# Two light tiles of the last stage moved behind the first two key tiles of the band stage

## The chip, the cores and the metric

The kernel runs as one program on the 8 cores of one Trainium2 chip. Every core gets the whole weight matrix and its own share of the tokens; the cores exchange nothing. The metric is the device time in microseconds (us) of the slowest core, as a median over runs. One execution was also taken with the profiler; the trace used here is that of its slowest core, core 1.

## What is computed

The reference is one layer of a streaming encoder: `u = RMSNorm(x) @ W_in`, whose columns are divided among four mixers, each gated by its own `z`, and `x += W_out(concat(silu(z) * mixer(u)))`, then a last RMSNorm. The mixers are (A) band attention over the own chunk and the 8 before it, from the columns aq, ak, av, az; (B) an mLSTM from mq, mk, mv, mo, mz; (C) a short gated convolution, `cb * conv3(cc * cx)`, gated by cz; (D) an S5 state space with a GLU from su, gated by sz. A group of columns is 512 wide, so each name stands for four tiles of 128 columns: cb 0 to cb 3, and so on.

## The kernel before, in words

A core owns 128 prompt tokens and 16 streaming tokens, and recomputes what it needs of the past.

**Tiles.** *Heavy* tiles (su, mk, mv, ak, av) are needed for past tokens too and are computed in three products of split weights (`three_products`, L655 to L659): ScalarE rounds a half tile of weights to its high part (`high_w`, L1097 to L1103), GpSimd subtracts to get the low part (`low_w`, L556 to L559), and TensorE multiplies (`heavy_half`, L661). *Light* tiles are needed for the own tokens only: 16 plain matmuls of 144 or 146 columns (`light_half`, L633 to L641), evacuated from PSUM by ScalarE (`evac_light`, L1105).

**Stages on TensorE.** WITH_PAST (su, mk, mv); OWN_MID (aq, az); the band stage WITH_BAND (ak 0, av 0, ak 1, av 1, ... av 3); the last stage OWN_LAST (cb, cz, sz, mixed with the band attention, the streaming attention and the GLU); OUT (the product with W_out, L1037 to L1053). `BESIDE` (L46 to L48) names the light tiles that are multiplied beside a heavy tile: in the band stage cc i behind ak i and cx i between the halves of av i.

**The S5 part inside the band stage.** For each of four groups f, VectorE computes kernels (`s5_front`, L1626 to L1670, which ends with Wc at L1665), TensorE turns and multiplies them (`s5_kernels(f)`, L820 to L837, between the halves of av f; its transposes are L830), then `s5_inputs(f)` (L846), then VectorE scans (`s5_back(f)`, L1672) and TensorE makes the outputs (`s5_outputs(f)`, L849 to L860) behind ak f+1, or for f = 3 in the last stage. `s5_gelu(f)` (L1196) on ScalarE follows, with 8 small stores from ScalarE's DMA queue, and 8 small loads for the next group.

**Weights.** `wr` has 4 slots of half a tile (512 KB each). SP issues the loads in the order of `HALVES` (L65 to L77) and, before each, waits until the half four places earlier has been used (L423 to L428). Behind certain halves SP also issues other transfers, in the same order of instructions (L465 to L534), among them: the S5 inputs and the Toeplitz blocks (`toeplitz`, L449: it waits for VectorE, writes to DRAM and reads back); behind cz 0's second half it waits for the end of the band stage (`BAND_USED`, L510) and loads the attention bias `abias` and the convolution's constants; behind cb 1's second half the streaming keys `kT` and `sbias`; behind cz 1's second half the streaming values `vc`; behind sz 0's second half it waits for the stores of all four `s5_gelu` and loads `gl` (L523, L524).

**The last stage's order on TensorE** (L1011 to L1032): cb 0, cz 0, cb 1, cz 1, `s5_outputs(3)`, cb 2, `band_scores(0)`, cz 2, sz 0, `band_turn(0)`, first half of sz 1, `band_values(0)`, `stream_scores`, second half of sz 1, cb 3, `stream_turn` (L918, which waits for the streaming softmax of VectorE, `ss_p`, L1761), cz 3 with `stream_values` between its halves, `stream_out`, `glu_products`, sz 2, `band_scores(1)`, sz 3. The OUT stage follows.

**Where light results lie.** `slot_of` (L319): cb, cz and sz are in `u_last`, whose place is that of the band stage's x, so nothing can be written there before the band stage has ended. `xt` (L166) held tokens and then `dg`, the diagonal of the first stage's norm (L171).

**PSUM.** The products go round three banks of `G`; before a tile starts, TensorE waits until the segment three places earlier is evacuated (`bank_free`, L396).

Of the kernel before, what the change touches and what calls it, by code (L numbers as in the profile page):

```python
# [18 lines left out]
NO = OWN + DT  # L19
# [23 lines left out]
WITH_BAND = [(n, i) for i in range(4) for n in ("ak", "av")]  # L43
OWN_LAST = [("cb", 0), ("cz", 0), ("cb", 1), ("cz", 1), ("cb", 2), ("cz", 2), ("sz", 0), ("sz", 1), ("cb", 3), ("cz", 3), ("sz", 2), ("sz", 3)]
OUT = [("out", i) for i in range(KT)]
BESIDE = {("su", 3): (("mq", 0), ("mq", 1)), ("mk", 0): (("mq", 2), ("mo", 0)), ("mv", 0): (("mq", 3), ("mo", 1))}  # L46
BESIDE.update(zip(WITH_PAST[6:], [(t,) for t in (("mo", 2), ("mo", 3), ("mz", 0), ("mz", 1), ("mz", 2), ("mz", 3))]))
BESIDE.update(zip(WITH_BAND, [((n, i),) for i in range(4) for n in ("cc", "cx")]))  # L48


# [60 lines left out]
def encoder_program(nc, x_own, x_tok, x_0, x_1, x_2, w_all, w_gate, g_in, g_out, gate_cols, m_init, bias_p, bias_s,  # L111
# [16 lines left out]
    with top:  # L128
# [37 lines left out]
        xt = sb("xt", [128, 3, D // 2])  # L166
# [92 lines left out]
        ak = s5buf("ak", [128, 4, NB])  # L259
# [26 lines left out]
        band_area = area(AREA[1], AREA[2])  # L286
        u_last = band_area("u_last", [128, 12, NO])
        avn = band_area("avn", [128, 5, 128])
# [28 lines left out]
        Ro = end_area("Ro", [128, NO])  # L317

        def slot_of(tile):  # L319

            name, i = tile
            if name in ("mq", "mo", "mz"):
                return u_first[:, 4 * ("mq", "mo", "mz").index(name) + i, 0:NO]
            if name in ("cc", "cx"):
                return u_first[:, 8 * ("cc", "cx").index(name) + i]
            if name in ("aq", "az"):
                return u_mid[:, 4 * ("aq", "az").index(name) + i]
            return u_last[:, 4 * ("cb", "cz", "sz").index(name) + i]

# [92 lines left out]
        def _(sp):  # L422
# [39 lines left out]
            for half in HALVES:  # L462
# [25 lines left out]
                if here == ("az", 0, 1):  # L488
# [6 lines left out]
                    sp.dma_start(dD[:, :, :, :], s5_d).then_inc(s0_in, 16)  # L495
                if here in (("ak", 1, 1), ("ak", 2, 1), ("ak", 3, 1), ("cb", 0, 1)):
                    f = (("ak", 1, 1), ("ak", 2, 1), ("ak", 3, 1), ("cb", 0, 1)).index(here)
                    if f < 3:
                        sp.wait_ge(front_done, f + 1)
                        load_bc(f + 1)  # L500
                    toeplitz(f)
                if here == ("cc", 1, 1):
# [4 lines left out]
                    sp.dma_start(m_out, m_end[:, :]).then_inc(stored, 16)  # L507
                if here == ("cz", 0, 1):

                    sp.wait_ge(bank_full, BAND_USED)  # L510
                    sp.dma_start(abias[:, :, :], bias_of(0)).then_inc(ab_in, 16)
                    sp.dma_start(cw[:, :, :], conv_w).then_inc(cv_in, 16)
                    sp.dma_start(cbuf[:, :, :], conv_buf).then_inc(cv_in, 16)
                if here == ("cb", 1, 1):
                    sp.dma_start(kT[:, :, :], k_cache_t).then_inc(cache_in, 16)
                    sp.dma_start(sbias[:, :], bias_s).then_inc(cache_in, 16)
                if here == ("cz", 1, 1):
                    sp.dma_start(vc[:, :, :], v_cache.rearrange("(t p) n -> p t n", p=128)).then_inc(cache_in, 16)
# [110 lines left out]
        def _(pe):  # L629
# [17 lines left out]
            def light(tile, between=None):  # L647
                if tile == ("mq", 0):
                    pe.wait_ge(xs_done, 1)
                light_half(tile, 0)  # L650
                if between:
                    between()
                light_half(tile, 1)
# [356 lines left out]

            light(("cb", 0))  # L1011
            light(("cz", 0))
            light(("cb", 1))
            light(("cz", 1))
            s5_outputs(3)
            light(("cb", 2))
            band_scores(0)
            light(("cz", 2))
            light(("sz", 0))
# [4 lines left out]
            light_half(("sz", 1), 1)  # L1024
            light(("cb", 3))
            stream_turn()
# [54 lines left out]
        def _(act):  # L1081
# [23 lines left out]
            def evac_light(tile):  # L1105
                name = tile[0]
                act.wait_ge(light_done, LIGHT_HALF_AT[(tile, 1)] + 1)
                if tile == ("cc", 0):

                    act.wait_ge(my_done, 2)  # L1110
                func = {"mo": ACT.Sigmoid, "mz": ACT.Silu, "az": ACT.Silu, "cz": ACT.Silu, "sz": ACT.Silu}.get(name, ACT.Copy)
                width = NX if name in ("cc", "cx") else NO
                fn(slot_of(tile), G[:, FIRST_SEGMENT[tile] % 3, 0:width], func).then_inc(evac_done, 1)  # L1113
# [237 lines left out]

            for tile in OWN_LAST[:4]:
                evac_light(tile)
                if tile == ("cz", 0):
                    store_heavy(WITH_BAND[-1])
            s5_gelu(3)
            evac_light(("cb", 2))
            band_front(0)
            evac_light(("cz", 2))
            evac_light(("sz", 0))  # L1360
# [6 lines left out]
            evac_light(("sz", 1))  # L1367
            evac_light(("cb", 3))
            act.wait_ge(spt_mm, 1)
# [32 lines left out]
        def _(dve):  # L1402
# [326 lines left out]
            dve.wait_ge(qb_done, 1)  # L1729
            dve.wait_ge(evac_done, FIRST_SEGMENT[("cb", 0)])  # L1730
            for a in range(2):
# [181 lines left out]
```

## Time and profile before

| | us |
|---|---|
| median of 3 runs (792.63 to 793.62) | 793.27 |
| the profiled execution, its own time | 798.15 |
| span of its slowest core (core 1) in the trace | 795.9 |
| spans of the 8 cores | 783.0 to 795.9 |
| TensorE busy on core 1 | 740.8 |

Times in the rows are counted from the first instruction of core 1. A row of a timeline gives start, duration, engine, line, what it writes and reads, how many instructions were merged, and in brackets how long the engine sat idle before it and what ended that. A queue is written with a q behind the engine: SPq, ACTq.

### The profile page before, as it was taken

How to read it: one execution, taken by the hardware profiler on the slowest of the kernel's cores; microseconds unless marked ns; L12 is line 12 of the kernel's file. 1: busy time of each engine (PE TensorE's matmuls, PEld its weight loads, DVE VectorE, ACT ScalarE, POOL GpSimd, SP SyncE). 2: the span in 40 equal slices, each digit the busy share in tenths (PEclk: the TensorE clock that was granted, in tenths of full speed). 3: DMA queues.
4: the chain of work that ended last, by engine and by line, in shares of the span. 5: the costliest groups of instructions: out<-in, count | busy, mean ns of one | idle time of the engine just before them, and what ended most of it. 6: DMA issues, size and time to landing. Idle time of an engine off the chain costs nothing.

```text
span 795.9 us, 12494 instructions; the slowest of 8 cores (783.0 to 795.9 us)
## 1 busy us (share of the span) xinstructions
PE 740.8 (93%) x5350; PEld 714.0 (90%) x5350; DVE 281.8 (35%) x643; ACT 201.1 (25%) x360; POOL 166.9 (21%) x155
## 2 busy tenths in 40 slices
PE   6999959989999999999999969599999977999995
PEld 6889959989999999999998969599998976898994
DVE  4810542006000000000122959869697602124202
ACT  4867313112120120110123102011120113342122
POOL 1001433221222231230102305113131174000011
PEclk8999989999999999999999989898999999999998
DMA  8995952441413222230775316544735699597694
GB/s 248 304 295 174 224 166 74 139 132 55 133 30 105 80 62 71 80 105 2 189 214 165 123 25 199 120 119 103 147 138 129 175 272 246 172 264 231 187 237 139
DMA packets 50682, 120.87 MB, mean 152 GB/s; under 512 B 12932, under 2 KB 22404, under 8 KB 50084
## 3 DMA queue, kind: packets, MB, share of 16 engines
q1 hardware_dynamic: 38580, 110.79, 48.5%
q10 hardware_dynamic: 12048, 9.29, 4.8%
q8 instruction: 42, 0.69, 0.4%
q14 instruction: 12, 0.10, 0.0%
HBM read 112.70 MB, written 9.38 MB: 153 GB/s over the span
## 4 chain that ended last, share of the span: by engine, by line
PE 63%; DMA 15%; DVE 14%; SPq 3%; ACT 2%; issue 1%; ACTq 1%; DVEq 0%
PE G L640 15%; PE G L657 11%; PE G L658 11%; PE G L659 11%; DMA wr<-w_all 7%; PE G L1051 7%; DMA xt<-x_tok 3%; DMA xs<-x_tok 3%; SPq L434 2%; DMA su_scratch<-su_ev 2%; DVE VT L1694 1%; DVE w L1649 1%; DVE E L1650 1%; DMA s_gelu<-T 1%; PE X L846 1%
## 5 line engine op out<-in xcount | busy, mean ns | idle before, releaser
L657 PE MATMUL G<-xhi,wparts 128*128 128x400 f32 (+2 forms) x832 | 270.0, 325 | 8.0 <-ACT su_ev L1126 8.0
L659 PE MATMUL G<-xhi,wparts 128*128 128x400 f32 (+2 forms) x832 | 266.3, 320 | 0.0
L658 PE MATMUL G<-xlo,wparts 128*128 128x400 f32 (+2 forms) x832 | 266.3, 320 | 0.0
L640 PE MATMUL G<-xs,wr 128*128 128x144 f32 (+1 forms) x1280 | 176.0, 297 | 14.0 <-DMA wr<-w_all 13.8
L640 PEld LDWEIGHTS G<-xs,wr 128*128 128x128 f32 x1280 | 169.3, 197 | 18.4 <-DMA wr<-w_all 15.7
L657 PEld LDWEIGHTS G<-xhi,wparts 128*128 128x128 f32 x832 | 158.1, 190 | 12.7 <-issue 9.4
L658 PEld LDWEIGHTS G<-xlo,wparts 128*128 128x128 f32 x832 | 158.1, 190 | 0.1
L659 PEld LDWEIGHTS G<-xhi,wparts 128*128 128x128 f32 x832 | 157.7, 190 | 0.0
L559 POOL TENSOR_TENSOR wparts<-wr,wparts 128x1024 fp32r<-128x1024 f32 x36 | 87.2, 2421 | 266.5 <-ACT wparts L1103 266.5
L1103 ACT ACTIVATE wparts<-wr 128x1024 fp32r<-128x1024 f32 x40 | 42.4, 1060 | 139.0 <-PE G L659 119.5
L1568 DVE COPY CT<-X 128x129 f32<-128x129 f32 x4 | 1.2, 293 | 184.5 <-PE X L766 184.5
L1051 PE MATMUL G<-u_last,wr 128*128 128x144 f32 x256 | 36.6, 286 | 0.0
L1051 PEld LDWEIGHTS G<-u_last,wr 128*128 128x128 f32 x256 | 33.5, 190 | 0.0
L1422 DVE SCALAR_TENSOR_TENSOR xlo<-xraw,gcol,xhi 128x384 fp32r<-128x384 f32 (+2 forms) x48 | 24.4, 576 | 9.4 <-ACT xhi L1088 9.4
L1140 ACT ACTIVATE past<-G 128x256 f32<-128x256 f32 (+1 forms) x24 | 10.1, 419 | 63.7 <-PE G L659 63.7
L1088 ACT ACTIVATE xhi<-xraw,gcol 128x384 fp32r<-128x384 f32 (+2 forms) x48 | 24.0, 576 | 8.3 <-DMA xraw<-x 5.5
L573 POOL TENSOR_TENSOR av<-av,Rb 128x656 f32<-128x656 f32 x4 | 6.4, 1599 | 82.2 <-ACT av L1145 82.2
L573 POOL TENSOR_TENSOR kv_own<-kv_own,Rb 128x144 f32<-128x144 f32 x8 | 3.9, 492 | 92.1 <-ACT past L1140 92.1
L1113 ACT ACTIVATE u_first<-G 128x144 f32<-128x144 f32 (+1 forms) x20 | 5.8, 291 | 59.4 <-PE G L640 43.2
L830 PE MATMUL X<-ident,Vt 128*128 128x128 f32 x32 | 6.1, 352 | 15.6 <-DVE Wc L1665 15.6
L1051 PE MATMUL G<-u_mid,wr 128*128 128x144 f32 x128 | 18.6, 288 | 1.5 <-DMA wr<-w_all 1.5
L619 POOL TENSOR_TENSOR osq<-osq 128x144 f32<-128x144 f32 x5 | 2.5, 491 | 83.6 <-ACT osq L1393 83.6
(359 smaller groups left out, 742.4 us busy)
## 6 DMA issues: line engine op xcount, KB each, us to landing
wr<-w_all SPq DMA_DIRECT2D x152, 512.0 KB, 5.7
xt<-x_tok SPq DMA_DIRECT2D x9, 512.0 KB, 11.3
xraw<-x SPq DMA_DIRECT2D x4, 800.0 KB, 19.4
xraw<-x SPq DMA_DIRECT2D x8, 384.0 KB, 11.5
xs<-x_tok SPq DMA_DIRECT2D x5, 512.0 KB, 11.8
su_scratch<-su_ev ACTq DMA_DIRECT2D x4, 520.0 KB, 2.8
u<-su_scratch ACTq DMA_DIRECT2D x32, 65.0 KB, 4.1
xraw<-x SPq DMA_DIRECT2D x4, 512.0 KB, 13.8
```

Source lines behind the costliest of these rows:

```text
L434: sp.dma_start(xraw[r][:, here], x_past[r][:, here, :]).then_inc(x_in[r][n], 16)
L559: g.tensor_tensor(wlo[:, kh], raw((tile, kh)), whi[:, kh].bitcast(F), SUB).then_inc(lo_done, 1)
L573: last = g.tensor_tensor(a, a, roots, MUL)
L640: last = mm(G[:, s % 3, 0:width], raw((tile, kh))[:, k % 8], xs[:, k, NX - width:NX], start=(k == 0), stop=(k == KT - 1))
L657: mm(o, whi[:, kh, k % 8], xhi[r][:, k], start=(k == 0), stop=False)
L658: mm(o, whi[:, kh, k % 8], xlo[r][:, k], start=False, stop=False)
L659: return mm(o, wlo[:, kh, k % 8], xhi[r][:, k], start=False, stop=(k == KT - 1))
L1051: last = mm(G[:, s % 3, NO * n:NO * n + NO], raw((tile, kh))[:, k % 8], y_tile(OUT_ROWS[k]), start=(k == 8 * halves[0]), stop=(k == 8 * ha ...
L1088: fn(xhi[r][:, k], xraw[r][:, k], ACT.Copy, scale=gcol[:, k:k + 1]).then_inc(x_hi, 1)
L1103: fn(whi[:, kh], raw((tile, kh)), ACT.Copy).then_inc(hi_done, 1)
L1140: fn(past[:, p0:p1], src, ACT.Copy, scale=scale).then_inc(evac_done, 1)
L1422: stt(xlo[r][:, k], xraw[r][:, k], gcol[:, k:k + 1], xhi[r][:, k].bitcast(F), MUL, SUB).then_inc(x_low, 1)
```

## The change

cb 0 and cz 0 leave the last stage. cb 0 is multiplied behind cc 0, after ak 0, and cz 0 behind cc 1, after ak 1. All eight cb and cz results lie in `u_conv`, which is the front of `xt`; `u_last` keeps only sz. In the last stage the other light tiles move up: three tiles (cb 1, cz 1, cb 2) stand ahead of `s5_outputs(3)` instead of four, cz 2 takes the place of cb 2, cb 3 that of cz 2, and no tile stands any more between sz 1 and `stream_turn`. SP's other transfers keep roughly their places among the loads; those that hung on cb 0, cz 0, cb 1 and cz 1 hang on cb 1, cz 1 and cb 2.

```diff
-OWN_LAST = [("cb", 0), ("cz", 0), ("cb", 1), ("cz", 1), ("cb", 2), ("cz", 2), ("sz", 0), ("sz", 1), ("cb", 3), ("cz", 3), ("sz", 2), ("sz", 3)]
+OWN_LAST = [("cb", 1), ("cz", 1), ("cb", 2), ("cz", 2), ("cb", 3), ("sz", 0), ("sz", 1), ("cz", 3), ("sz", 2), ("sz", 3)]
...
+BESIDE[("ak", 0)] += (("cb", 0),)
+BESIDE[("ak", 1)] += (("cz", 0),)
...
-        u_last = band_area("u_last", [128, 12, NO])
+        u_last = band_area("u_last", [128, 4, NO])
...
+        u_conv = xt.rearrange("p a n -> p (a n)")[:, 0:8 * NO].rearrange("p (a n) -> p a n", a=8)
...
-            return u_last[:, 4 * ("cb", "cz", "sz").index(name) + i]
+            if name in ("cb", "cz"):
+                return u_conv[:, 4 * ("cb", "cz").index(name) + i]
+            return u_last[:, i]
...
-                if here in (("ak", 1, 1), ("ak", 2, 1), ("ak", 3, 1), ("cb", 0, 1)):
+                if here in (("ak", 1, 1), ("ak", 2, 1), ("ak", 3, 1), ("cb", 1, 0)):
...
-                if here == ("cz", 0, 1):
+                if here == ("cz", 1, 0):
                     sp.wait_ge(bank_full, BAND_USED)
                     sp.dma_start(abias[:, :, :], bias_of(0)).then_inc(ab_in, 16)
...
-                if here == ("cb", 1, 1):
+                if here == ("cz", 1, 1):
                     sp.dma_start(kT[:, :, :], k_cache_t).then_inc(cache_in, 16)
                     sp.dma_start(sbias[:, :], bias_s).then_inc(cache_in, 16)
-                if here == ("cz", 1, 1):
+                if here == ("cb", 2, 1):
                     sp.dma_start(vc[:, :, :], v_cache.rearrange("(t p) n -> p t n", p=128)).then_inc(cache_in, 16)
...
-            light(("cb", 0))
-            light(("cz", 0))
             light(("cb", 1))
             light(("cz", 1))
+            light(("cb", 2))
             s5_outputs(3)
-            light(("cb", 2))
+            light(("cz", 2))
             band_scores(0)
-            light(("cz", 2))
+            light(("cb", 3))
             light(("sz", 0))
             band_turn(0)
             light_half(("sz", 1), 0)
             band_values(0)
             stream_scores()
             light_half(("sz", 1), 1)
-            light(("cb", 3))
             stream_turn()
...
-            for tile in OWN_LAST[:4]:
+            for tile in OWN_LAST[:3]:
                 evac_light(tile)
-                if tile == ("cz", 0):
+                if tile == ("cb", 1):
                     store_heavy(WITH_BAND[-1])
             s5_gelu(3)
-            evac_light(("cb", 2))
+            evac_light(("cz", 2))
             band_front(0)
-            evac_light(("cz", 2))
+            evac_light(("cb", 3))
             evac_light(("sz", 0))
...
             evac_light(("sz", 1))
-            evac_light(("cb", 3))
...
-            dve.wait_ge(evac_done, FIRST_SEGMENT[("cb", 0)])
+            dve.wait_ge(evac_done, FIRST_SEGMENT[("cb", 1)])
```

## Rows read from the trace of the kernel before

**Rows 1.** The page, busy time by engine: busy us, share of the span, instructions.
```profile
PE 740.8 (93%) x5350; PEld 714.0 (90%) x5350; DVE 281.8 (35%) x643; ACT 201.1 (25%) x360; POOL 166.9 (21%) x155
```
**Rows 2.** Timeline of TensorE in the band stage: the S5 kernels' first matmuls.
```profile
464.38 1.97 PE L830 MATMUL X<-ident,Vt 128*128 128x128 f32 x8 [5.99 <-DVE Wc L1665]
...
516.08 1.97 PE L830 MATMUL X<-ident,Vt 128*128 128x128 f32 x8 [7.96 <-DVE Wc L1665]
...
565.08 1.03 PE L830 MATMUL X<-ident,Vt 128*128 128x128 f32 x8
...
612.78 1.10 PE L830 MATMUL X<-ident,Vt 128*128 128x128 f32 x8 [1.63 <-DVE Wc L1665]
```
**Rows 3.** Timeline of TensorE in the last stage: light tiles and the S5 outputs.
```profile
645.34 5.86 PE L640 MATMUL G<-xs,wr 128*128 128x144 f32 x32 [3.83 <-DMA wr<-w_all]
651.03 0.53 PE L857 MATMUL X<-XS,Wc 128*128 128x36 f32 x4
...
674.91 3.03 PE L640 MATMUL G<-xs,wr 128*128 128x144 f32 x16 [4.14 <-DMA wr<-w_all]
...
681.98 6.15 PE L640 MATMUL G<-xs,wr 128*128 128x144 f32 x48
```
**Rows 4.** Timeline of TensorE: cc 0 and cc 1 in the band stage.
```profile
443.05 4.15 PE L640 MATMUL G<-xs,wr 128*128 128x146 f32 x32
...
494.99 5.90 PE L640 MATMUL G<-xs,wr 128*128 128x146 f32 x32
```
**Rows 5.** DMA view, one weight load each: issued at 445.23, then at 498.92.
```profile
wr<-w_all SPq DMA_DIRECT2D x1, 512.0 KB, 4.0
...
wr<-w_all SPq DMA_DIRECT2D x1, 512.0 KB, 6.7
```
**Rows 6.** Windows: stretch, length, busy us (instructions) by engine, PEclk, DMA share, GB/s.
```profile
464.38:468.00 3.62, 3.62 (x43) 2.90 (x44) 0.44 (x2) 1.09 (x2) 0.00 (x0) 0.51 0.16 36
500.63:508.12 7.49, 7.49 (x51) 7.16 (x49) 7.01 (x15) 0.29 (x1) 0.00 (x0) 1.00 0.99 242
516.08:519.00 2.92, 2.92 (x40) 2.22 (x40) 0.00 (x0) 0.91 (x2) 0.00 (x0) 0.50 0.19 44
628.00:651.03 23.03, 17.71 (x128) 17.28 (x128) 4.83 (x21) 2.85 (x6) 13.26 (x33) 0.93 0.92 273
```
**Rows 7.** Timelines of VectorE and GpSimd, end of the second group's kernels.
```profile
510.08 2.78 DVE L1661 TENSOR_TENSOR w<-PW,BC 128x576 f32<-128x576 f32 x1
...
515.27 0.76 DVE L1665 TENSOR_TENSOR Wc<-Wc,w 128x576 f32<-128x576 f32 x1
...
509.35 2.89 POOL L559 TENSOR_TENSOR wparts<-wr,wparts 128x1024 fp32r<-128x1024 f32 x1 [13.10 <-ACT wparts L1103]
```
**Rows 8.** Timeline of SP's queue around the end of the band stage.
```profile
622.49 0.82 SPq L428 DMA_DIRECT2D wr<-w_all  x2
628.02 0.39 SPq L511 DMA_DIRECT2D abias<-bias_p  x1
...
629.99 2.29 SPq L428 DMA_DIRECT2D wr<-w_all  x2
...
633.90 2.29 SPq L428 DMA_DIRECT2D wr<-w_all  x2
```
**Rows 9.** DMA view: loads issued at 629.99 (cb 1) and 635.87 (cz 1), and vc at 636.24.
```profile
wr<-w_all SPq DMA_DIRECT2D x1, 512.0 KB, 5.3
...
wr<-w_all SPq DMA_DIRECT2D x1, 512.0 KB, 12.2
...
vc<-v_cache SPq DMA_DIRECT2D x1, 1024.0 KB, 15.3
```
**Rows 10.** The chain of waits, between the GELU and the weights of sz 1.
```profile
660.24 8.30 DMA s_gelu<-T
...
668.98 5.89 DMA wr<-w_all
```
**Rows 11.** Timeline of VectorE: the last step of the streaming softmax.
```profile
684.68 0.49 DVE L1761 TENSOR_SCALAR sS<-sS,sst 128x528 f32<-128x528 f32 x1
```

More of the change, by code:

```diff
@@ L495, in _ @@
                     sp.dma_start(dD[:, :, :, :], s5_d).then_inc(s0_in, 16)
-                if here in (("ak", 1, 1), ("ak", 2, 1), ("ak", 3, 1), ("cb", 0, 1)):
-                    f = (("ak", 1, 1), ("ak", 2, 1), ("ak", 3, 1), ("cb", 0, 1)).index(here)
+                if here in (("ak", 1, 1), ("ak", 2, 1), ("ak", 3, 1), ("cb", 1, 0)):
+                    f = (("ak", 1, 1), ("ak", 2, 1), ("ak", 3, 1), ("cb", 1, 0)).index(here)
                     if f < 3:
```

## The prediction

> **What bounds the kernel now.** I read the page first, then TensorE's timeline from the band stage to the output product, then the windows, the DMA view and SP's timeline of the two stages that the change touches. TensorE is busy for 93% of the span [rows 1], so time is won only where it sits idle or runs at half clock. Two places matter here.
>
> In the band stage TensorE waits for VectorE, which computes the S5 kernels: 5.99 us ahead of the first group's transposes, 7.96 us ahead of the second's, nothing ahead of the third's, 1.63 us ahead of the fourth's [rows 2]. No weight load ends these waits. After the two long ones the clock is low: 0.51 of full from 464.38 to 468.00 and 0.50 from 516.08 to 519.00 [rows 6], which is the 1.2 GHz level, and the same eight transposes take 1.97 us there, against 1.03 and 1.10 us after no wait and after 1.63 us [rows 2].
>
> In the last stage TensorE waits for weights: 3.83 us ahead of cz 1's second half, 4.14 us ahead of sz 1 [rows 3]. From 628.00, when the band stage ends, to 651.03, when `s5_outputs(3)` starts, the DMA engines are 92% busy and move 273 GB/s [rows 6].
>
> So the change carries light matmuls, with their 2 x 1 MB of weights, from a stretch that lacks transfers to one that lacks TensorE work. The sum of TensorE work stays.
>
> **The change part by part.**
>
> *cb 0 in the band stage.* A light tile takes about 4.1 us of TensorE (cc 0: 4.15) [rows 4]; that fits into the 5.99. Its first half's weights are asked for as early as those of ak 1 are now. The second half's load is issued when cc 0's first half has been used, at 445.23; the load issued then now landed after 4.0 us [rows 5], at 449.2, about when TensorE gets to it (443.05 + 4.15 + 2.05). If it took the other row's 6.7 us, it would cost 2.7 us, of which 1.9 are still cover. VectorE's first kernels don't depend on it and end where they did, at 464.38. Cost taken: 0; the idle time falls to 1.9 us. It lies nearest to the fourth group's 1.63 us, which left the clock at full, so I take full clock from 464.38: the 3.62 us at 0.51 shrink by 1.8. Bounds: 0 (the clock still falls) and 1.8.
>
> *cz 0 in the band stage.* It stands between cc 1 and av 1. Its second half's load is issued when cc 1's first half has been used, at 498.92 in the present clock; SP has nothing else queued ahead of it, but ScalarE's queue is then sending the small S5 loads and stores. The load issued at 498.92 took 6.7 us [rows 5]. With the 1.8 from above: issued 497.1, landed 503.8. TensorE has finished cc 1 at 500.63 - 1.8 = 498.8 and cz 0's first half at 500.9, so it waits 2.9 us. Then half a tile (2.05) and the first half of av 1 (7.49) [rows 6]: TensorE reaches the second group's kernels at 513.3. ScalarE loads its table for Silu once more for cz 0; it then waits for av 1 anyway. Had the weights come after 4.0 us, 510.6.
>
> VectorE's side: its second kernels follow from the first `s5_inputs`, so they come 1.8 earlier: 516.05 - 1.8 = 514.2. One multiply among them took 2.78 us while its equal took 0.76, and it overlaps GpSimd's subtraction at 509.35 to 512.24 [rows 7]. That subtraction prepares ak 2 and waits for the first half of av 1; in the changed kernel it starts after 513.3, so the multiply should lose its 2.0 us and VectorE be done at 512.2. TensorE is then the later one and the group starts at 513.3, which is 2.8 earlier than 516.08. The Trainium skill (SBUF — State Buffer, the part on its two separate sides) says that a GpSimd operation and a VectorE operation with two SBUF inputs lock each other out for a whole instruction; by that rule the 2.0 us go; if the row had another cause, 514.2 would decide and the sum be 0.9 us smaller.
>
> The wait left there is short, so the 2.92 us at 0.50 become about 1.6: 1.3 more. Band stage together: **4.1 us** earlier at its end. Bounds: 0 (both low clocks stay, VectorE no earlier) and 5.2 (weights early: 512.2, and 1.3). The later groups pass it on, since at 565.08 both engines arrive together and at 612.78 VectorE is late by 1.63 [rows 2], and both come from the second group.
>
> *The last stage up to `s5_outputs(3)`.* Now four tiles stand ahead of it, then three. But the wait for the band stage's end, which SP makes ahead of `abias`, moves half a tile forward: of the weights, four halves are loaded ahead of it now (two of them at 622.49, `abias` at 628.02) [rows 8], three after the change. Counted in the present times: cz 1's second half is issued where cb 1's first is now, at 629.99, which landed after 5.3 us [rows 8, 9], at 635.3; TensorE is there at 634.0 and waits 1.3. Behind it come `kT` and `sbias`, then cb 2, where cz 1 is now. cz 1's second half landed at 635.87 + 12.2 = 648.1 [rows 9]; in the new order one half (512 KB) less lies ahead, which at 273 GB/s [rows 6] is 1.9 us: 646.2. With half a tile behind it, and about a microsecond for a low clock after such a wait (32 matmuls took 5.86 instead of 4.1 after the 3.83) [rows 3], `s5_outputs(3)` starts at 649.0 instead of 651.03: **2.0 us**. Bounds: cb 2 lands with `vc`, whose transfer ended at 651.5 [rows 9]: 2.6 later than now; no wait but the 1.3: three tiles and 1.3 are 13.6 us, 9.4 earlier. The rows of cz 1 have the nearest order of transfers, so I stay by them.
>
> *From there to sz 1.* Three light tiles, before and after. The end is set by a chain that starts at `s5_outputs(3)`: its GELU, the eight stores (the last lands 8.30 us after its issue), `gl`, and only then sz 1's load, 5.89 us [rows 10], which SP holds back behind them. TensorE ends with 4.14 us of waiting there [rows 3], which covers a table load more on ScalarE. The chain moves with its start; gain and loss 0. If the stores met more transfers, their 8.30 us would grow; if fewer, at most those 4.14 us are to be won.
>
> *cb 3 no longer ahead of `stream_turn`.* From 681.98 three halves take 6.15 us [rows 3]; the softmax that `stream_turn` needs ends at 684.68 + 0.49 = 685.17 [rows 11], under that cover. With one half (2.05) TensorE is there at 684.0 and waits 1.1: **2.9 us** won instead of 4.1. Bounds 2.0 (ScalarE's steps a little later) and 4.1.
>
> *Without cost:* the place of the results (the operands have the same shapes), and the convolution on GpSimd, whose inputs come no later. The output stage moves as a whole.
>
> Sum: 4.1 + 2.0 + 2.9 = 9.0 us. The rows are those of one execution of 798.15 us with a span of 795.9; it is 4.9 above the median of the runs, 2.2 of it outside the span. I take the difference from the median: 793.27 - 9.0 = **784.3 us**.
>
> **The rivals.**
>
> *Half of it (chance 0.18).* The last stage is held by its transfers, and `s5_outputs(3)` starts no earlier; in the band stage only one low clock goes. 1.8 + 0 + 2.9 = 4.7: 788.6. For it: the 92% of DMA time. Against: half a tile less is to be moved ahead of sz 1.
>
> *More (0.08).* Transfers don't order themselves as now and cb 2 comes early: 6 us instead of 2.0: 780.3.
>
> *No change (0.06).* The tiles are not hidden, the change doesn't do what it says: cz 0's weights come so late that the second group starts at 521, and the band stage loses the 4.9 us that the last stage wins: 793.3. Its load would have to land at 511.5, 14.4 us after its issue, against 6.7 us in the slower of the like rows [rows 5].
>
> *Slower (0.08).* With three halves instead of four in store at the band stage's end, cb 2's loads share the engines with `kT`, `sbias` and `vc`, and everything behind `s5_outputs(3)` is late. It decides from the point where the 7.0 us won elsewhere are eaten: cb 2 landing at about 655. If it landed at 657, `s5_outputs(3)` would start 9 us late: 793.27 - 4.1 - 2.9 + 9 = 795.3. For it: `vc`, issued 0.4 us behind cz 1, was under way at the same time. Against: even that ended at 651.5 [rows 9].
>
> **How the numbers follow.** The forecast has 0.60. The range reaches from 779.8 (band 5.2, last stage 5.4, 2.9) to 790.5 (neither clock nor S5 outputs win, only the 2.9): it takes in the forecast, half of it, and most of the larger gain; no change and slower, 0.14, are left out. Faster by over 0.2% (1.6 us, about what a measurement of this kernel tells from no change): 0.60 + 0.18 + 0.08 = 0.86; same 0.06; slower 0.08.
>
> **What would show it.** In the changed trace: the first two waits of [rows 2] at about 1.9 and 1 us or less, with transposes of about 1.1 us; a wait for weights of about 3 us within cz 0; the VectorE multiply at 0.76; the band stage ending near 624; a wait of some 8 us in all for weights among cz 1 and cb 2, `s5_outputs(3)` 21 us behind the band stage's end; a new wait of about 1 us at `stream_turn`, for VectorE. I am wrong if the transposes still take 1.97 us, if `s5_outputs(3)` stands 23 us or more behind the band stage, or if the output stage is longer.

## The result and the profile after

The changed kernel takes 787.35 us (median of 19 runs) where the kernel before took 797.02 in the same job; the ratio is 0.9896, 95% interval 0.9874 to 0.9918. The prediction's 784.3 against 793.27 is a ratio of 0.9887. The profiled execution took 788.54 us; its slowest core is core 7, with a span of 786.3.

The sum came out, but in part by luck: the band stage gave 3.2 us in one execution and lost 1.4 in another where 4.1 were forecast, and the stage from `s5_outputs(3)` to `band_values(0)` gave 3.7 and 4.8 where nothing was. The eight cores of the profiled execution differ by up to 18 us in their spans, so stages are compared as medians over all eight, with the lowest and highest core behind them. "S5 group" stands for the first transposes of a group's kernels, "output product" for the first matmul of the OUT stage. In one experiment, the last, the four cores of one die ran at a granted clock of 0.81 for stretches of up to 15 us, so its stage lengths are those of the other four.

```
stage, us (lowest to highest core)         before              after               after, a second execution   forecast
first to second S5 group                   52.2 (51.5-52.7)    49.9 (48.0-54.8)    51.3 (48.0-54.5)
second S5 group to the band stage's end    112.1 (111.8-112.7) 110.6 (110.0-115.0) 114.8 (110.4-116.6)
  both together                            164.3               161.1               165.7                       -4.1
band stage's end to s5_outputs(3)          22.9 (19.8-25.6)    20.1 (18.0-23.0)    20.3 (17.6-25.6)            -2.0
s5_outputs(3) to band_values(0)            28.8 (25.9-34.1)    25.1 (21.7-27.4)    24.0 (21.0-26.7)             0
band_values(0) to stream_turn              9.6                 6.5                 6.5                         -2.9
stream_turn to the output product          19.9                20.0                20.0                         0
output product to the end                  86.2                86.8                86.4                         0
```

The start of the first group did not move: it lies between 450 and 464 us on the eight cores of either kernel (medians 457.2 and 456.5), so the 5 us between its row below and that in [rows 2] are a difference between two cores.

The four S5 groups on TensorE's timeline, core 7, with the second half of cz 0 between the first two (answers to [rows 2, 4]):

```profile
459.06 1.75 PE L836 MATMUL X<-ident,Vt 128*128 128x128 f32 x8 [2.04 <-DVE Wc L1668]
...
502.20 4.21 PE L646 MATMUL G<-xs,wr 128*128 128x144 f32 x16 [4.76 <-DMA wr<-w_all]
...
513.84 1.03 PE L836 MATMUL X<-ident,Vt 128*128 128x128 f32 x8
...
563.27 1.97 PE L836 MATMUL X<-ident,Vt 128*128 128x128 f32 x8 [5.03 <-DVE Wc L1668]
...
613.43 1.09 PE L836 MATMUL X<-ident,Vt 128*128 128x128 f32 x8 [1.60 <-DVE Wc L1668]
```

The first two waits shrank as meant, 5.99 to 2.04 and 7.96 to nothing. In their place stand 4.76 us for cz 0's weights and 5.03 ahead of the third group, which had no wait in [rows 2] and at most 1.64 on the other cores of the kernel before. Windows of the same core (columns as in [rows 6]): behind the first, second and third group, and from the band stage's end to `band_values(0)`.

```profile
459.06:461.80 2.74, 2.73 (x41) 2.02 (x41) 0.00 (x0) 0.95 (x2) 0.00 (x0) 0.55 0.23 54
513.84:516.50 2.66, 2.66 (x49) 2.29 (x48) 0.49 (x2) 2.03 (x3) 1.27 (x1) 1.00 0.35 132
563.27:567.00 3.73, 3.73 (x43) 3.02 (x44) 0.49 (x2) 1.08 (x2) 0.00 (x0) 0.50 0.16 35
...
628.67:673.71 45.04, 36.15 (x264) 34.37 (x263) 9.20 (x27) 12.82 (x22) 26.34 (x67) 0.92 0.89 283
```

The low clock behind the second group went on every core. Behind the first it stayed on three of eight (0.54 to 0.55; 1.00 on the others), after waits of 2.04 to 2.05 us; of the others three had waits of 1.97 to 2.04 as well, two of 1.10 and 1.45. Behind the third it is new, on the three cores with the 5.03.

VectorE and GpSimd on the same core (answers to [rows 7]): one multiply of the first, second and third group's kernels each, and GpSimd's subtractions that run beside the first and the third.

```profile
454.63 2.79 DVE L1666 TENSOR_TENSOR Wc<-PW,BC 128x576 f32<-128x576 f32 x1
...
504.66 0.76 DVE L1664 TENSOR_TENSOR w<-PW,BC 128x576 f32<-128x576 f32 x1
...
559.62 2.81 DVE L1667 TENSOR_TENSOR w<-PW,BC 128x576 f32<-128x576 f32 x1
...
454.27 2.54 POOL L565 TENSOR_TENSOR wparts<-wr,wparts 128x1024 fp32r<-128x1024 f32 x1 [11.80 <-ACT wparts L1107]
...
559.47 2.34 POOL L565 TENSOR_TENSOR wparts<-wr,wparts 128x1024 fp32r<-128x1024 f32 x1 [11.44 <-ACT wparts L1107]
```

The clash of [rows 7], a VectorE multiply drawn out to 2.8 us beside a subtraction of GpSimd, left the second group (0.76) and came back in the third (2.81, beside a subtraction that begins 0.15 us ahead of it). In the first group either kernel has one (2.74 us before, 2.79 after).

The last stage on TensorE's timeline, core 7 (answers to [rows 3]): cb 2, `s5_outputs(3)`, the first half of sz 1, `stream_turn`.

```profile
644.37 7.17 PE L646 MATMUL G<-xs,wr 128*128 128x144 f32 x32 [5.35 <-DMA wr<-w_all]
651.37 0.53 PE L863 MATMUL X<-XS,Wc 128*128 128x36 f32 x4
...
671.55 2.23 PE L646 MATMUL G<-xs,wr 128*128 128x144 f32 x16 [1.57 <-DMA wr<-w_all]
...
680.24 0.66 PE L927 MATMUL X<-ident,sS 128*128 128x128 f32 x4 [1.02 <-DVE sS L1764]
```

The new wait at `stream_turn` is 1.02 us on all eight cores. The chain of waits between the GELU and sz 1 (answers to [rows 10], where the stores took 8.30):

```profile
658.72 5.23 DMA s_gelu<-T
...
664.39 7.12 DMA wr<-w_all
```

And SP's queue: `w_glu` (1 MB) is now asked for 12 us ahead of `s5_outputs(3)`; in the kernel before it was asked for at 651.60, with it.

```profile
639.41 0.85 SPq L526 DMA_DIRECT2D wg<-w_glu  x1
```

### The profile page after: what moved, and what is told of

Same layout as the page of the kernel before. It is cut to its first block, busy times and chain, and to the rows that moved or that the text cites. A ratio compares the mean times of both kernels' runs of the same rounds, so it can differ in the third digit from the quotient of the medians.

```text
span 786.3 us, 12497 instructions; the slowest of 8 cores (768.4 to 786.3 us)
## 1 busy us (share of the span) xinstructions
PE 738.1 (94%) x5350; PEld 711.5 (90%) x5350; DVE 280.7 (36%) x643; ACT 204.5 (26%) x363; POOL 165.3 (21%) x155
## 4 chain that ended last, share of the span: by engine, by line
PE 63%; DMA 15%; DVE 14%; SPq 3%; ACT 2%; issue 1%; ACTq 0%; DVEq 0%
PE G L646 14%; PE G L663 11%; PE G L665 11%; PE G L664 11%; DMA wr<-w_all 7%; PE G L1055 7%; DMA xt<-x_tok 3%; DMA xs<-x_tok 3%; SPq L440 1%; DVE E L1653 1%; DMA su_scratch<-su_ev 1%; DVE w L1652 1%; PE X L852 1%; SPq L434 1%; DVE E L1654 1%
## 5 line engine op out<-in xcount | busy, mean ns | idle before, releaser
L1055 PE MATMUL G<-u_first,wr 128*128 128x144 f32 x128 | 18.7, 289 | 0.0
L1743 DVE SCALAR_TENSOR_TENSOR aS<-X,abias 128x1024 f32<-128x1024 f32 x4 | 4.9, 1224 | 38.5 <-PE X L889 26.9
L708 PE MATMUL X<-xhi,gx 128*16 128x384 f32 (+2 forms) x48 | 15.8, 330 | 2.9 <-POOL gx L585 2.9
## 6 DMA issues: line engine op xcount, KB each, us to landing
xraw<-x SPq DMA_DIRECT2D x4, 512.0 KB, 12.9
```

Source lines behind the costliest of these rows:

```text
L708: last = mm(GX[r], gx[:, k], part[r][:, k], start=(k == 0 and n == 0), stop=(k == KT - 1 and n == 1))
L1055: last = mm(G[:, s % 3, NO * n:NO * n + NO], raw((tile, kh))[:, k % 8], y_tile(OUT_ROWS[k]), start=(k == 8 * halves[0]), stop=(k == 8 * ha ...
```

## The experiments

Each ran beside the kernel before on one chip; ratios are to that kernel, with their 95% interval. The intervals are some 0.3% either way, so most verdicts rest on stage lengths. What these repeat to, the table above shows: last-stage medians of the changed kernel lie within 1.1 us of each other, those of the band stage within 5.

**1. Only cb 0 moved.**

```diff
-BESIDE[("ak", 1)] += (("cz", 0),)
...
+OWN_LAST = [("cz", 0), ("cb", 1), ("cz", 1), ("cb", 2), ("cz", 2), ("sz", 0), ("sz", 1), ("cb", 3), ("cz", 3), ("sz", 2), ("sz", 3)]
```

> Only cb 0 is moved; cz 0 stays the first tile of the last stage, and all that follows keeps the order of the kernel before (cb 3 between sz 1 and stream_turn, w_glu loaded when s5_outputs(3) starts). Stage lengths are medians over the 8 cores; kernel before and changed kernel stand in brackets. Theory, each stage has its own cause: the wait ahead of the first S5 group 2.0 us, from there to the second group 50.4 us [52.2, 49.9] because only the clock is won, a wait of about 8 us ahead of the second group as before; band stage's end to s5_outputs(3) 20.1 us [22.9, 20.1], since three tiles stand there as in the changed kernel; s5_outputs(3) to band_values(0) 28.8 us [28.8, 25.1], because w_glu again travels with the GELU stores; band_values(0) to stream_turn 9.6 us [9.6, 6.6]. Together about 4.6 us under the kernel before, ratio 0.994. Rival for the third stage: it became shorter because one light tile less stood ahead of it; then 25.1 us here too and a ratio of 0.990.

Ratio 0.9931 (0.9909 to 0.9954). First wait 1.9 to 2.1 us; first to second group 50.8, with the second wait at 8.0 to 9.7. Up to `s5_outputs(3)` 21.3, then 26.4, then 9.3. The third stage lies between theory (28.8) and rival (25.1): the place of `w_glu` alone does not decide it.

**2. Only cz 0 moved.**

```diff
-BESIDE[("ak", 0)] += (("cb", 0),)
...
+OWN_LAST = [("cb", 0), ("cb", 1), ("cz", 1), ("cb", 2), ("cz", 2), ("sz", 0), ("sz", 1), ("cb", 3), ("cz", 3), ("sz", 2), ("sz", 3)]
```

> Only cz 0 is moved; cb 0 stays the first tile of the last stage, whose order is otherwise that of the kernel before. (GpSimd's convolution also waits for cb, which costs nothing.) Theory: the wait ahead of the first S5 group stays at 6.0 us and the clock behind it at 0.5; the second half of cz 0 waits 1 to 6 us for its weights, as in the changed kernel; the multiply of VectorE takes 0.76 us instead of 2.78, so from the first to the second group 50.2 us [before 52.2, changed 49.9], and the clock behind the second group gives 1.3 us more. Last stage as with cb 0 alone: 20.1, 28.8 and 9.6 us. Together about 6 us under the kernel before, ratio 0.9925. Rival: VectorE's time to the second group is not changed by cz 0 (the clash moves with it): 52.2 us with cz 0 in the wait, ratio 0.9965.

Ratio 0.9948 (0.9916 to 0.9980). The first wait stayed at 5.99; cz 0's second half waited 0.4 to 2.9. First to second group 51.4: between the two again. Three cores have a wait of 5.0 to 5.3 ahead of the third group; in experiment 1 no core has it. They are the cores with the shortest waits within cz 0 (0.4, 1.2 and 1.5 us), so late weights are not what brings it. The last stage has experiment 1's order, and took 20.6, 28.3 and 9.6: from the band stage's end to `band_values(0)` 49.4 and 46.4 for the same order, so 3 us is what such a median can miss by between two kernels.

**3. cb 3 put back as cover ahead of `stream_turn`.**

```diff
-            light(("cb", 3))
             light(("sz", 0))
...
             light_half(("sz", 1), 1)
+            light(("cb", 3))
             stream_turn()
```

> The changed kernel with cb 3 put back between sz 1 and stream_turn, so that two tiles, not three, stand between s5_outputs(3) and sz 1. Theory, the chain GELU, stores, gl, load of sz 1 sets the time: s5_outputs(3) to band_values(0) stays at 25.1 us, TensorE waits about 4 us more ahead of sz 1, and band_values(0) to stream_turn is 9.6 us again instead of 6.6; together 3 us slower than the changed kernel, ratio to the kernel before 0.9935. Rival, TensorE's work sets it: 21.0 us and 9.6 us, about 1 us faster than the changed kernel, ratio 0.988.

Ratio 0.9894 (0.9852 to 0.9936); the stages follow the rival, TensorE's work. `s5_outputs(3)` to `band_values(0)` fell to 20.1 us, `band_values(0)` to `stream_turn` rose to 9.3; together 29.4 against 31.6 in the changed kernel. So the 3.0 us at `stream_turn` are not won: the tile costs about as much where it went. On most cores TensorE no longer waits there for weights but for the band softmax, as on core 5's timeline:

```profile
665.28 2.40 PE L898 MATMUL X<-ident,aS 128*128 128x128 f32 x10 [2.52 <-DVE aS L1750]
```

**4. The kernel before with `w_glu` asked for one tile sooner.**

```diff
-                if here == ("cz", 2, 1):
+                if here == ("cb", 2, 1):
                     sp.dma_start(wg[:, :, :], w_glu).then_inc(glu_in, 16)
```

> The kernel before with one edit: w_glu (1 MB) and b_glu are asked for behind cb 2's second half instead of behind cz 2's, one light tile ahead of s5_outputs(3), as in the changed kernel. Theory: what the changed kernel won between s5_outputs(3) and sz 1 is this; the last of the eight GELU stores lands 5.2 to 6.4 us after its issue instead of 7 to 8.3, and s5_outputs(3) to band_values(0) takes 25 to 26 us instead of 28.8; to s5_outputs(3) nothing changes (22.9 us) or up to 1 us is lost. Ratio 0.996 to 0.9975. Rival: the stores were quicker for another reason (fewer loads under way at all): 28.8 us, ratio 1.000.

The stage did what the theory said: `s5_outputs(3)` to `band_values(0)` 25.7 us instead of 28.8, up to `s5_outputs(3)` 22.9 as before; the last store landed 14.7 us behind `s5_outputs(3)` instead of 16.9 (13.7 in the changed kernel). The ratio, 0.9996 (0.9961 to 1.0031), does not show the 3 us; it could just hold them.

**5. Four halves in store at the band stage's end.**

```diff
-                if here == ("cz", 1, 0):
+                if here == ("cz", 1, 1):
                     sp.wait_ge(bank_full, BAND_USED)
                     sp.dma_start(abias[:, :, :], bias_of(0)).then_inc(ab_in, 16)
```

> The changed kernel, but SP's wait for the band stage's end, with abias and the convolution's constants, stands behind cz 1's second half instead of its first: four halves are asked for ahead of the wait again, as in the kernel before. Stage lengths are medians over the 8 cores. Theory, the transfers in front of cb 2 set s5_outputs(3): cz 1's second half is under way 2 to 5 us earlier, its wait of 0.7 to 3 us goes, and cb 2 lands up to 1.9 us earlier (512 KB at 273 GB/s less in front of it after the band stage's end): band stage's end to s5_outputs(3) 18.2 us instead of 20.1, the rest unchanged, ratio to the kernel before 0.987. Rival: kT and sbias in front of cb 2 keep it where it is, 20.1 us, ratio 0.9896.

Ratio 0.9911 (0.9878 to 0.9945), 19.7 us to `s5_outputs(3)`: the rival. cz 1's waits are under 0.9 us, but cb 2's grew to 3.6 to 6.5. What stands in front of cb 2 as a whole counts, not the order in it.

**6. The streaming keys later.**

```diff
-                if here == ("cz", 1, 1):
+                if here == ("cz", 2, 1):
                     sp.dma_start(kT[:, :, :], k_cache_t).then_inc(cache_in, 16)
...
-                if here == ("cb", 2, 1):
+                if here == ("cb", 3, 1):
                     sp.dma_start(vc[:, :, :], v_cache.rearrange("(t p) n -> p t n", p=128)).then_inc(cache_in, 16)
```

> The changed kernel with the streaming keys later: kT and sbias (1.3 MB) are asked for behind cz 2's second half instead of cz 1's, vc (1 MB) behind cb 3's second half instead of cb 2's. Theory, cb 2 queues behind kT and sbias: it lands about 4.7 us earlier (1.3 MB at 273 GB/s), TensorE's wait for it (2.5 to 5.4 us on the cores of the changed kernel) falls under 1 us, and band stage's end to s5_outputs(3) is 16 to 17 us instead of 20.1; but kT and vc now travel with the GELU stores, whose last lands later than 13.7 us behind s5_outputs(3), so that s5_outputs(3) to band_values(0) grows from 25.1 to 27 to 29 us. Together from 2 us faster than the changed kernel to level with it, ratio 0.987 to 0.990. Rival: not the keys but cz 1's late second half is what TensorE waits for; then 19 us or more to s5_outputs(3).

To `s5_outputs(3)` 15.1 us instead of 20.1, the theory's 5; then 31.0 instead of 25.1. Together 45.9 against 45.2 in the changed kernel; ratio 0.9910 (0.9876 to 0.9943). Core 4's timeline shows one wait at cz 1's second half, and the other now behind `s5_outputs(3)`, at sz 0:

```profile
639.06 7.82 PE L646 MATMUL G<-xs,wr 128*128 128x144 f32 x48 [2.21 <-DMA wr<-w_all]
646.72 0.53 PE L863 MATMUL X<-XS,Wc 128*128 128x36 f32 x4
...
667.34 7.21 PE L646 MATMUL G<-xs,wr 128*128 128x144 f32 x32 [3.27 <-DMA wr<-w_all]
```

Order inside the stretch moved the wait and did not remove it.

**7. ScalarE's 16 small transfers behind cz 0.**

```diff
+                for tile in between:
+                    evac_light(tile)
                 if f < 3:
                     load_u8(f + 1)
...
-                    s5_gelu(i - 1)
-                evac_lights(tile)
+                    s5_gelu(i - 1, BESIDE[tile] if i == 1 else ())
+                if tile != ("ak", 1):
+                    evac_lights(tile)
```

> The changed kernel, but behind ak 1 ScalarE evacuates cc 1 and cz 0 before it issues the 8 loads for the second S5 group and the 8 GELU stores of the first, so that these 16 small transfers no longer run beside the load of cz 0's second half. Theory: they are what delays that load; it lands 4 to 5 us after its issue on every core instead of 4 to 9, TensorE's wait within cz 0 (1.2 to 6.0 us) falls under 1.5 us everywhere, the second S5 group starts 48.0 to 48.5 us behind the first on every core (48.0 to 54.8 in the changed kernel), and the wait of 5.0 us ahead of the third group on the late cores goes. Slowest cores 4 to 6 us earlier, ratio 0.984 to 0.988. Rival: the load is late for another reason (weights of ak and av, the store of ak): waits and stage lengths as in the changed kernel, ratio 0.9896.

First to second group 48.5 us (48.0 to 49.6) on the eight cores, waits within cz 0 of 0 to 2.3 us: the theory; its landing time is a little longer than foreseen (5.9 us on core 0). The wait ahead of the third group is left on two cores; the changed kernel has it on three and on five. Ratio 0.9891 (0.9855 to 0.9926): the interval holds the theory's 0.988 and the rival's 0.9896. Core 0's timeline, cz 0's second half and the second group:

```profile
499.81 3.22 PE L646 MATMUL G<-xs,wr 128*128 128x144 f32 x16 [1.87 <-DMA wr<-w_all]
510.72 1.03 PE L836 MATMUL X<-ident,Vt 128*128 128x128 f32 x8
```

The Trainium skill (DMA: Bandwidth & Descriptors, "Issuing engines are not separate DMA queues") says that transfers started by different engines run on the same 16 DMA engines and interleave; the trace agrees. On core 7 of the changed kernel ScalarE's 8 loads and 8 stores ran beside SP's load, which landed after 8.8 us; on core 0 here they came behind it, and it landed after 5.9.

**8. `gl` behind sz 1.**

```diff
-                if here == ("sz", 0, 1):
+                if here == ("sz", 1, 1):
                     sp.wait_ge(gelu_out, 4 * LC * 16)
```

> The changed kernel, but SP's wait for the GELU stores and the load of gl stand behind sz 1's second half instead of sz 0's, so that sz 1's weights are asked for without waiting for the stores. Theory, the chain GELU, stores, gl, load of sz 1 sets the time to sz 1 in the kernel before (s5_outputs(3) to band_values(0) 28.8 us) and in the changed one (25.1 us): freed of it, sz 1's first half lands before TensorE gets to it and the stretch takes the 20.6 us of its work (17.4 to band_turn(0), 3.2 behind it); 4.5 us faster than the changed kernel, ratio 0.984. Rival, the bytes set it, not the chain: sz 1's loads run beside the stores and land about 21 us behind s5_outputs(3) as now, 24 to 25 us, ratio 0.989.

22.6 us, half way between theory (20.6) and rival (24 to 25). Sz 1 was asked for 11.7 us behind `s5_outputs(3)` instead of 14.2, and landed 20.2 behind it instead of 21.3: the chain is one limit, the DMA engines the next. Ratio 0.9913 (0.9881 to 0.9945).

**9. Three transfers asked for by need.**

```diff
-                if here == ("cz", 1, 1):
+                if here == ("cz", 2, 1):
                     sp.dma_start(kT[:, :, :], k_cache_t).then_inc(cache_in, 16)
...
-                if here == ("cb", 2, 1):
+                if here == ("sz", 1, 1):
                     sp.dma_start(vc[:, :, :], v_cache.rearrange("(t p) n -> p t n", p=128)).then_inc(cache_in, 16)
-                if here == ("cz", 2, 1):
+                if here == ("cz", 3, 1):
                     sp.dma_start(wg[:, :, :], w_glu).then_inc(glu_in, 16)
...
-                if here == ("sz", 0, 1):
+                if here == ("cz", 3, 1):
                     sp.wait_ge(gelu_out, 4 * LC * 16)
```

> The changed kernel with three transfers asked for nearer to their use: kT and sbias (1.3 MB) behind cz 2's second half, vc (1 MB) behind sz 1's, w_glu (1 MB) and gl, with SP's wait for the GELU stores, behind cz 3's. Theory, from the band stage's end to sz 1 the bytes that are asked for set the time (45.2 us from the band stage's end to band_values(0) in the changed kernel): 2 MB less in that stretch are 7.3 us at 273 GB/s, 38 us, with 15 to 16 us to s5_outputs(3); the two stages behind it have room, so stream_turn to the output product stays at 20 us and the output stage at 87. 7 us faster than the changed kernel, ratio 0.981. Rival, the chain through the GELU stores sets it, bytes or not: 15 us to s5_outputs(3), then about 23, also 38 us; told apart by where TensorE waits, for sz 0 and sz 1 or not at all. Second rival: the 2 MB are missed later, cz 3 and sz 2 wait for their weights, and the total stays at 0.9896.

From the band stage's end to `band_values(0)` 39.0 us instead of 45.2 (38 foreseen), 15.9 of them to `s5_outputs(3)`; `stream_turn` to the output product stays at 20.0, the output stage at 86.6, but on seven cores `stream_scores` now waits 0.6 to 2.6 us for vc (`band_values(0)` to `stream_turn` 7.3 instead of 6.5). Ratio 0.9856 (0.9820 to 0.9893), short of the theory's 0.981; the slowest cores are those with the late cz 0. The first rival, the chain alone, falls: TensorE still waits for sz 1 (1.3 to 3.1 us on five cores), although nothing holds its load back any more.

**10. Both together, and 11. the changed kernel once more.** The edits of 7 and 9.

> The same three transfers moved, and ScalarE's order behind ak 1 as in the run with the quiet load (cc 1 and cz 0 evacuated ahead of the 16 small S5 transfers). Theory: both gains add, since they lie in different stages: first to second S5 group 48.0 to 49.6 us on every core, band stage's end to band_values(0) 38 us, ratio 0.978 to 0.981. Rival: they don't add, because an earlier second group only waits for VectorE at the third: as without the quiet load.

> The changed kernel once more, unchanged, to see how far stage lengths repeat: first to second S5 group 48 to 55 us depending on the core, band stage's end to s5_outputs(3) 20 us, from there to band_values(0) 25 us, to stream_turn 6.5 us; ratio 0.9896 within 0.003.

The two edits together: 776.76 us, ratio 0.9779 (0.9750 to 0.9807); the changed kernel beside it: 788.00 us, 0.9915 (0.9887 to 0.9944). This version beats both kernels. The gains add: the two band rows of the table come to 159.4 us together, the last stage to 39.1. Windows of core 0: the band stage's end to `band_values(0)`, to the output product, to the end.

```profile
618.51:660.67 42.16, 37.43 (x265) 35.88 (x263) 9.26 (x27) 12.93 (x22) 26.35 (x67) 0.88 0.90 236
660.67:687.40 26.73, 25.10 (x245) 22.47 (x245) 5.85 (x10) 12.31 (x21) 0.98 (x2) 1.00 0.86 266
687.40:775.10 87.70, 77.28 (x642) 73.49 (x640) 23.36 (x41) 23.59 (x50) 6.82 (x11) 0.97 0.66 207
```

Against the changed kernel's window above, 9.9 MB instead of 12.7 pass in the stretch (GB/s times its length). What left it passes in the next one, at a DMA share of 0.86.

**12. The kernel before, transfers by need, no tile moved.** The edits of 9 at the matching places.

```diff
-                if here == ("cb", 1, 1):
+                if here == ("cb", 2, 1):
                     sp.dma_start(kT[:, :, :], k_cache_t).then_inc(cache_in, 16)
...
-                if here == ("cz", 1, 1):
+                if here == ("sz", 1, 1):
                     sp.dma_start(vc[:, :, :], v_cache.rearrange("(t p) n -> p t n", p=128)).then_inc(cache_in, 16)
-                if here == ("cz", 2, 1):
+                if here == ("cz", 3, 1):
                     sp.dma_start(wg[:, :, :], w_glu).then_inc(glu_in, 16)
...
-                if here == ("sz", 0, 1):
+                if here == ("cz", 3, 1):
                     sp.wait_ge(gelu_out, 4 * LC * 16)
```

> The kernel before, no tile moved, with the same three transfers asked for nearer to their use: kT and sbias behind cb 2's second half, vc behind sz 1's, w_glu, gl and SP's wait for the GELU stores behind cz 3's. Theory, the last stage up to sz 1 is bound by the bytes asked for in it, and the moved tiles only took 2 MB out of it: without moving them the stretch from the band stage's end to band_values(0) falls from 52.6 us to about 43, that is 18 to s5_outputs(3), four tiles with short waits, and 24 to 25 from there; the band stage keeps its 52.2 us from the first to the second group, band_values(0) to stream_turn its 9.6. 9 to 10 us faster than the kernel before, ratio 0.988, level with the changed kernel. Rival, in the kernel before the moved tiles' work is in the way as well: 47 us or more, ratio 0.993 or worse.

The stretch took 41.7 us (39.4 to 44.8) instead of 51.6 on the same four cores of the kernel before: 16.4 to `s5_outputs(3)`, then 25.4. The theory's 43 in the stage, and the rival's 47 falls. On core 7 four light tiles run without a wait, where [rows 3] show 3.83 us within them:

```profile
615.75 16.31 PE L640 MATMUL G<-xs,wr 128*128 128x144 f32 x128
```

and its window has TensorE busy for 37.58 of 39.46 us:

```profile
615.93:655.39 39.46, 37.58 (x297) 36.04 (x296) 9.22 (x27) 12.06 (x22) 25.12 (x64) 0.98 0.90 262
```

The ratio, 0.9956 (0.9891 to 1.0020), leaves out the theory's 0.988: the 10 us of the stage do not show in the kernel's time, whose slowest cores lay on the other die, and its interval is too wide to rank it against the moved tiles. Part was given back: `stream_scores` waits up to 2.1 us for vc, and the output stage is 1.3 us longer (87.5).

## Why the prediction was right and wrong

The total came from terms that erred in opposite directions, so that it came out is luck in part.

*cb 0 in the band stage.* The tile is free: the wait left is 2.0 (1.9 forecast; 1.1 and 1.5 on two cores). The step "so I take full clock from 464.38" held on five cores of eight and not on the slowest.

*cz 0 in the band stage.* Its weights were late by 1.2 to 6.0 us (2.9 forecast), the clash left the second group, its low clock went. The step that failed is **"The later groups pass it on, since at 565.08 both engines arrive together"**. In the seven executions here whose band stage is the changed kernel's (56 cores), 28 cores wait about 5 us ahead of the third group (5.03 on core 7 above). On all 28 one VectorE operation ahead of it takes over 2 us, and on none of the other 28. These 28 need 165.9 us from the first group to the band stage's end, the others 160.0; the median of all 56 is 164.6, that of the 24 cores of three kernels with the old band stage 163.7. So the band stage won nothing on the median where 4.1 were forecast. The Trainium skill (SBUF — State Buffer, on its two separate sides) says that a GpSimd operation and such a VectorE operation lock each other out for a whole instruction; the trace agrees, 2.81 against 0.76 us. The prediction used that to let the clash vanish from the second group, and did not ask where else the two could meet.

What goes with it, core by core, is the clock under one light tile, cc 2, which TensorE multiplies behind `s5_outputs(1)`. In the fourteen executions here (112 cores), 35 cores have the wait of 5 us, and on all 35 the 32 matmuls of cc 2 take 4.24 us; on the 77 others they take 5.56 to 7.16. In the kernel before it is 5.90 to 7.11 on all eight cores. Core 7 of the changed kernel, cc 2 and the next subtraction of GpSimd, and core 2, with VectorE's last step for the group between them (the granted clock during cc 2 is 1.00 and 0.71):

```profile
546.79 4.24 PE L646 MATMUL G<-xs,wr 128*128 128x146 f32 x32
...
559.47 2.34 POOL L565 TENSOR_TENSOR wparts<-wr,wparts 128x1024 fp32r<-128x1024 f32 x1 [11.44 <-ACT wparts L1107]
```

```profile
543.03 5.90 PE L646 MATMUL G<-xs,wr 128*128 128x146 f32 x32
...
556.65 0.76 DVE L1668 TENSOR_TENSOR Wc<-Wc,w 128x576 f32<-128x576 f32 x1
...
557.40 2.37 POOL L565 TENSOR_TENSOR wparts<-wr,wparts 128x1024 fp32r<-128x1024 f32 x1 [13.12 <-ACT wparts L1107]
```

The second group starts at 513.84 on core 7 and at 510.11 on core 2. Counted from there, TensorE ends av 2's first half 1.7 us sooner on core 7, the subtraction that hangs on it starts 1.7 us sooner, and VectorE is still multiplying; on core 2 VectorE has just done. So, as far as these cores show, a low clock in the kernel before kept the clash out of the third group, and "both engines arrive together" took that low clock for granted. One core of experiment 12, where no tile is moved, bears this out: there cc 2 takes 4.24 us, and the clash and the 5.03 us are back. No run sets this clock on purpose, and why it stays up on some cores is open. Late weights alone do not decide it: the waits within cz 0 are 1.7 to 6.4 us on the 28 cores and 0.7 to 6.1 on the other 28. With the quiet load three cores of 16 have it, and the median is 159.8, the forecast's 4 us.

*Band stage's end to sz 1.* Forecast 2.0 and 0; the medians fell by 2.8 and 3.7, and that of the whole stretch by 7.3 (52.6 to 45.2). The term "From there to sz 1 ... gain and loss 0" was mis-sized, though its bound of 4.14 covers the 3.7. The prediction counted tiles behind `s5_outputs(3)` and missed that `w_glu`'s 1 MB is asked for one tile sooner against it: experiment 4 gives 3.1 us of the stage to that alone. The other part is TensorE's: one tile (4.1) less in the stretch, whose busy time falls from 41.1 to 36.2. How the two divide is not settled; experiments 1 and 2 differ by 3 us for one order. That transfers hold the stretch is shown: taking some 2.6 MB out shortens it by 6 us (9) or 10 (12), while order inside it changes it by 2 us at most, which such medians can miss by (5, 6). The amount alone does not set its length: 12.9 MB passed in it before and 12.7 after, 7 us sooner. One reading was wrong without touching the sum: the 3.83 us of [rows 3] stand ahead of cz 1's first half, not its second, as all 32 matmuls of the tile come behind them.

*cb 3 no longer ahead of `stream_turn`.* 2.9 forecast, 3.0 measured, with the new wait of 1.02 (1.1). But experiment 3 shows it to be the same tile's time at another place, not a gain of its own.

*Output stage.* 0 forecast; 86.2 to 86.8.

Of the rivals, "half of it" named the right stage for the wrong half: the last stage is held by transfers, yet gave more than its share, and the band stage gave none. "No change" had the right mechanism, late cz 0 weights, but the load was late by less than it needed (5.3 to 9.9 us to landing on the eight cores, not 14.4).

## What to carry to other kernels

Before work is moved out of a stretch that waits for transfers, count the bytes that are asked for in it and when each is needed: here moving three loads nearer to their use shortened the stretch by 6 us beside the moved tiles, and by 10 us without them. A tile put into an engine's idle time also moves what other queues do at that moment; look for the next place where two engines meet, and at all cores, since the slowest one sets the time and may be one of the few that meet the clash.

## What the runs showed of the hardware that was not expected

A wait of the same length did not always end at the same clock: behind the first S5 group, after waits of 1.9 to 2.1 us, the granted clock over the next 3.6 us was 0.53 to 0.56 in some cores and 1.00 in others of the same execution (low on three of six such cores in the changed kernel, on four of eight in experiment 1). In the kernel before, after waits of 6 to 10 us, it was 0.50 to 0.61 over the next 3.6 us on all eight cores, which is the lower level, 1.2 GHz, for all or most of that stretch. It also fell where no wait came before, only the small matmuls of `s5_outputs(1)`, and again not on every core: cc 2 behind them took 4.24 us on three cores of the changed kernel and 5.82 to 7.16 on five (granted clock 0.71 on core 2).

Eight stores of 9 KB took 6.7 to 8.3 us each on core 1 of the kernel before, where the 1 MB of `w_glu` was asked for just ahead of them. The medians of the eight cores are 5.2 to 8.0 us there, 4.5 to 6.1 in experiment 4 and 2.9 to 6.3 in the changed kernel, where `w_glu` was asked for sooner. The DMA view of the stores behind `s5_outputs(3)` on the slowest core of each (median from issue to landing; six of the eight stores in the first row; in the changed kernel the slowest core has the lowest median of the eight):

```profile
s_gelu<-T ACTq DMA_DIRECT2D x6, 9.0 KB, 7.2
```

```profile
s_gelu<-T ACTq DMA_DIRECT2D x8, 9.0 KB, 6.1
```

```profile
s_gelu<-T ACTq DMA_DIRECT2D x8, 9.0 KB, 2.9
```
